# Router logits from the unscaled input, and state space tiles paired across row groups with one PSUM bank each

**Profiler page.** One profiled execution on the slowest core, in us unless ns is written; L12 is line 12 of the kernel. 1 busy time (PEld: TensorE's weight loads), 2 busy tenths in 40 slices (PEclk: granted clock), 3 DMA queues, 4 the chain that ended last, 5 costly groups with the idle time before them and its releaser, 6 DMA issues.

```text
span 2117.5 us, 29525 instructions
## 1 busy us (share of the span) xinstructions
PE 1964.9 (93%) x11984; PEld 1719.5 (81%) x11984; DVE 1379.1 (65%) x1908; ACT 1069.9 (51%) x1575; POOL 0.2 (0%) x4
## 2 busy tenths in 40 slices
PE   7996999999999989998998999979997699899997
PEld 5886677777777769997887999869997577799996
DVE  3635899999999966654334655436555995165552
ACT  3232889888888864443334444344444221254442
POOL 0000000000000000000000000000000000000000
PEclk9997999999999999999999999989999576999999
DMA  6325799999999955542343555235542000545520
GB/s 238 117 90 209 297 362 359 366 357 364 364 366 352 369 227 184 187 167 68 123 130 149 190 188 182 84 119 196 187 165 105 15 1 20 189 159 188 188 79 20
DMA packets 45662, 408.71 MB, mean 193 GB/s; under 512 B 4801, under 2 KB 10433, under 8 KB 11345
## 3 DMA queue, kind: packets, MB, share of 16 engines
q1 hardware_dynamic: 40688, 398.86, 50.3%
q10 hardware_dynamic: 4832, 7.90, 1.2%
HBM read 405.66 MB, written 1.08 MB: 192 GB/s over the span
## 4 chain that ended last, share of the span: by engine, by line
PE 69%; DVE 26%; ACT 3%; issue 1%; DMA 0%; DVEq 0%; ACTq 0%; SPq 0%
PE wk L1495 24%; DVE ws_moe L1014 15%; PE acc L1473 12%; PE wk L357 7%; PE wk L968 3%; PE wk L1751 3%; PE wk L363 2%; PE wk L919 2%; PE wk L312 2%; PE acc L885 2%; DVE rstd L284 1%; PE acc L709 1%; PE acc L1780 1%; DVE sq L1081 1%; DVE xp_moe L1036 1%
## 5 line engine op out<-in xcount | busy, mean ns | idle before, releaser
L1014 DVE TENSOR_TENSOR ws_moe<-ring,ws_moe 128x1024 fp32r<-128x1024 f32 x384 | 447.2, 1214 | 4.6 <-ACT ws_moe L1007 4.4
L1007 ACT ACTIVATE ws_moe<-ring 128x1024 fp32r<-128x1024 f32 x384 | 384.7, 1051 | 5.1 <-PE wk L968 2.1
L1495 PE MATMUL wk<-hx,gu 128*128 128x256 f32 x2112 | 277.2, 289 | 4.8 <-DVE hx L1511 4.5
L1495 PEld LDWEIGHTS wk<-hx,gu 128*128 128x128 f32 x2112 | 265.8, 195 | 10.1 <-DVE hx L1511 6.7
L968 PE MATMUL wk<-ws_moe,xp_moe 128*128 128x512 f32 x1024 | 269.5, 405 | 1.5 <-issue 1.5
L1473 PE MATMUL acc<-hh_ffn,dn_ffn 128*128 128x256 f32 x2112 | 267.1, 283 | 0.0
L1495 PE MATMUL wk<-hx,gu_ffn 128*128 128x256 f32 x2112 | 260.6, 283 | 0.0
L1473 PEld LDWEIGHTS acc<-hh_ffn,dn_ffn 128*128 128x128 f32 x2112 | 259.5, 192 | 0.0
L1495 PEld LDWEIGHTS wk<-hx,gu_ffn 128*128 128x128 f32 x2112 | 256.6, 192 | 0.0
L1452 ACT ACTIVATE hT<-hT 128x256 f32<-128x256 f32 x88 | 36.9, 419 | 370.5 <-DVE hT L1527 370.5
L968 PEld LDWEIGHTS wk<-ws_moe,xp_moe 128*128 128x128 f32 x1024 | 187.9, 189 | 43.6 <-issue 2.6
(11 more groups left out here) (334 smaller groups left out, 2446.1 us busy)
## 6 DMA issues: line engine op xcount, KB each, us to landing
ring<-in_u_moe SPq DMA_DIRECT2D x129, 1536.0 KB, 8.4
ring<-in_u_ffn SPq DMA_DIRECT2D x88, 1536.0 KB, 6.2
ring<-in_u_qkv SPq DMA_DIRECT2D x12, 1024.0 KB, 5.1
ring<-in_u_ple SPq DMA_DIRECT2D x8, 1280.0 KB, 5.5
ring<-in_u_in SPq DMA_DIRECT2D x9, 1024.0 KB, 5.1
ring<-in_u_glu SPq DMA_DIRECT2D x8, 1024.0 KB, 5.0
ring<-in_u_out SPq DMA_DIRECT2D x4, 1024.0 KB, 4.7
ring<-in_u_o SPq DMA_DIRECT2D x4, 1024.0 KB, 4.9
```

Source lines behind the costliest of these rows:

```text
L1007: e.activation(WS[:, n % NWS, 0, :], piece(x), ACT.Copy).then_inc(s.m_hi, 1)
L1014: e.tensor_tensor(WS[:, n % NWS, 1, :], piece(x), WS[:, n % NWS, 0, :].bitcast(F32), SUB).then_inc(s.m_lo, 1)
L1495: m = e.matmul(b[:, a * T:(a + 1) * T], gu_of(c, f)[:, x, a * 1024 + k * 128:a * 1024 + (k + 1) * 128], HX[:, y, k, :], start=k == 0 and a ...
```

**Old kernel.**

| what | value |
|---|---|
| time, median of 3 runs | 2118.27 us (2115.51 to 2120.81) |
| the profiled execution | 2119.32 us, span 2117.5 us |
| TensorE busy | 1964.9 us (93%) |
| VectorE busy | 1379.1 us (65%) |
| ScalarE busy | 1069.9 us (51%) |
| chain that ended last | PE 69%, DVE 26%, ACT 3%, issue 1% |
| mean granted TensorE clock | 0.947 of full speed |

**Computes.**

```python
def rmsnorm(x, g):
    return x * lax.rsqrt(jnp.mean(x * x, axis=-1, keepdims=True) + EPS) * g

# router, for h = rmsnorm(x, ffn_norm_g)
lg = h @ w_router_group + b_group                # 4 groups, the best one is taken
p_group = softmax(lg)[g_sel]
le = (h @ w_router_expert + b_expert)[g_sel]     # 8 experts of that group
le_top, e_loc = lax.top_k(le, 2)
gates = p_group * softmax(le_top)
# every chosen expert: (silu(h @ w_gate) * (h @ w_up)) @ w_down, times its gate, added to x

# state space block: 64 groups of 16 channels, 64 complex states each
bu = einsum('gph,bcgh->bcgp', b_bar, u)          # drive
xs = associative_scan(a_bar, bu)                 # recurrence over time
y = einsum('ghp,bcgp->bcgh', c, xs).real + d * u
z = gelu(y) @ w_glu + b_glu                      # then the gated linear unit
```

**Modification.** The router's matmuls now take `xT` before the norm, with the gain multiplied into the router's weights once, early. The sums run between them. The root of the mean square is turned token by token into a column of 128 partitions by a matmul, and its reciprocal `rc` scales logits and `h2`. ScalarE applies only the gain to `hT`. The transposes stand ahead of the ranking, the exponentials' results are read after the choice of experts, several small VectorE operations are merged, and three of the first eight splits stand behind the router's operations.
In the state space block a step takes tiles 2m and 2m+1. Each tile's drive has a bank of its own (two pairs of banks in turn), and the matmuls of the two tiles alternate. The small product `CB` goes to the accumulator's fourth bank.

```diff
         def moe_pe(e):
-            sums_pe(e, "ffn")
-            h_tile(e, "ffn")
...
+            def logits(j):
+                x_pair(e, "mix", j)
+                for k in range(2 * j, 2 * j + 2):
+                    for q in range(2):
+                        m = e.matmul(bl[:, q * 36:(q + 1) * 36], xT[:, k, q * 128:(q + 1) * 128], wr[:, k, :], start=k == 0 and q == 0,
+                                     stop=k == 7, skip_group_check=True)
...
+            logits(0)
+            for j in range(1, 4):
+                logits(j)
+                sums_of(j - 1)
+            sums_of(3)
+
+            bank_read(e, K("norm", "ffn"))
+            b = bank_in(e, K("root"))
             for q in range(2):
-                for k in range(8):
-                    m = e.matmul(b[:, q * 36:(q + 1) * 36], hT[:, k, q * 128:(q + 1) * 128], wr[:, k, :], start=k == 0, stop=k == 7)
+                m = e.matmul(b[:, 2 * q:2 * q + 2], rstd[:, norms("ffn") % 2, q * 128:(q + 1) * 128], cs("ident", 0, 2), start=True, stop=True)
             m.then_inc(s.filled, 1)
...
         def moe_act(e):
             split_hi(e, *parts[0:3])
             squares_act(e, "ffn", "mix")
+
+            def gained(k):
+                e.activation(hT[:, k, :], xT[:, k, :], ACT.Copy, scale=sm("ffn_g", k, k + 1)).then_inc(s.xg, 1)
+
+            gained(0)
+            gained(1)
+            split_hi(e, *parts[3:5])
             root(e, "ffn")
-            e.activation(shift[64:128, :], cs("ident", 64, 128)[64:128, :], ACT.Copy).then_inc(s.m_shift, 1)
-            split_hi(e, *parts[3:NWS])
+            for k in range(2, 8):
+                gained(k)
             e.wait_ge(s.gex, 1)
             e.activation(gex, gex, ACT.Exp).then_inc(s.gexd, 1)
...
+                    e.activation(h2[:, q, hf * 512:(hf + 1) * 512], b[:, :], ACT.Copy, scale=rc[:, q:q + 1]).then_inc(freed[k % 4], 1)
...
         def moe_dve(e):
-            scaled(e, "ffn", hT, xT, sm("ffn_g"))
-            split_lo(e, *parts[3:NWS])
+            split_lo(e, *parts[3:5])
             router_dve(e)
-            choose(e, 0)
-            gather_lo(e, 0, 0, wkt[2])
-            gather_lo(e, 0, 1, wkt[3])
+            split_lo(e, *parts[5:6])
+            for hf, i in enumerate(first_banks):
+                gather_lo(e, 0, hf, wkt[i])
+                split_lo(e, *parts[6 + hf:7 + hf])
...
         def tile_of(m, x):
-            return 8 * (m // 4) + m % 4 + 4 * x
+            return 2 * m + x
...
+        def drives(m):
+            return wk[:, 2 * (m % 2):2 * (m % 2) + 2, 0:T].rearrange("p x (z t) -> p x z t", z=2)
 
         def drive_pe(e, m):
...
+            if m >= 2:
+                e.wait_ge(s.vfree, m - 1)
+            v = drives(m)
+            for z, (Bz, aBz) in enumerate(((Bre, aBre), (Bim, aBim))):
+                for w, odd in ((aBz, 0), (Bz, 1)):
+                    for x in range(2):
+                        k, rr = rows_of(tile_of(m, x))
+                        q = e.matmul(v[:, x, z, :], w[rr, k, :], steps(hT[rr, k, :])[odd], start=z == 0 and not odd, stop=odd == 1,
+                                     skip_group_check=True)
+            q.then_inc(s.vfull, 1)
...
-                    if x == 0:
-                        e.wait_ge(s.W, m + 1)
-                    X = xx[m % 3]
+                e.wait_ge(s.W, m + 1)
+                for x, i, even, odd in two:
                     e.matmul(odd, Cre[:, i, :], X[:, x, 0, :], start=False, stop=False, skip_group_check=True)
+                for x, i, even, odd in two:
                     e.matmul(odd, nCim[:, i, :], X[:, x, 1, :], start=False, stop=True, skip_group_check=True)
```

In `router_dve` the loops over the four groups become single operations with broadcast operands:

```diff
-            for g in range(4):
-                ohg = goh[:, :, g:g + 1].broadcast_to([128, 2, 8])
-                own(e.tensor_tensor(comb[:, :, 8 * g:8 * g + 8], c8, ohg, MUL))
...
+            e.tensor_tensor(by_group(M), all_groups(both), ohg, MUL).then_inc(s.M, 1)
...
+            own(e.tensor_tensor(by_group(comb), all_groups(c8), ohg, MUL))
```

More of the change, by code:

```diff
@@ L106 @@
     "E gl_in gl cum expN glc expE mixed vz S P nrm qz gm "
-    "logits gex gexd e2 e2d M flag late h2 sel m_hi m_lo m_used m_gl m_fold m_sil m_act m_tr m_mh m_mhl "
+    "logits wrg xg rc gex gexd e2 e2d M flag late h2 sel m_hi m_lo m_used m_gl m_fold m_sil m_act m_tr m_mh m_mhl "
     "m_last m_yl m_y m_gat m_xh m_xl m_gt m_G m_comb m_shift "
@@ L150, in program @@
         acc = ctx.enter_context(nc.psum_tensor("acc", [128, 4, 512], F32))
-        wkt = [ctx.enter_context(nc.psum_tensor(f"wk{i}", [128, 512], F32)) for i in range(4)]
+        wk = ctx.enter_context(nc.psum_tensor("wk", [128, 4, 512], F32))
+        wkt = [wk[:, i, :] for i in range(4)]
         acc3 = acc[:, :, :].rearrange("p b (h t) -> p (b h) t", t=T)
@@ L826, in program @@
         m2, oh2, e2, p1, p2 = R[:, :, 35:36], R[:, :, 36:44], R[:, :, 44:45], R[:, :, 45:46], R[:, :, 46:47]
+        picked = Sel[1][:, 0, 0, :].rearrange("p (a e g) -> p a e g", a=2, e=8)
         c8, both, mtop = R[:, :, 48:56], R[:, :, 64:72], R[:, :, 95:96]
         norms.then("ffn")
-        K.then(("norm", "ffn"), "logits", "rank", *[("h2", q, hf) for q in range(2) for hf in range(2)])
+        K.then("logits", ("norm", "ffn"), "root", *[("h2", q, hf) for hf in range(2) for q in range(2)], "rank")
         before_moe = [sum(1 for k in K.place.values() if k % 4 == i) for i in range(4)]
+        rank_bank = K("rank") % 4
+        first_banks = [i for i in range(4) if i != rank_bank][1:]
         parts = [(u, i) for u in range(NH + 1) for i in range(6) if (i < 4 or u > 0) and (i >= 4 or u < NH)]
@@ L923, in moe_pe @@
         def moe_pe(e):
-            sums_pe(e, "ffn")
-            h_tile(e, "ffn")
             wr = by_k(sm("w_r"))
-            b = bank_in(e, K("logits"))
+            bl, bs = bank_in(e, K("logits")), bank_in(e, K("norm", "ffn"))
+            e.wait_ge(s.wrg, 1)
+            def logits(j):
[4 more added lines that the diff above has]
+                                     stop=k == 7, skip_group_check=True)
+                if j == 3:
+                    m.then_inc(s.filled, 1)
@@ new lines, in sums_of @@
+            def sums_of(j):
+                e.wait_ge(s.sqk, 4 * sq_at("ffn") + j + 1)
+                for i in range(2 * j, 2 * j + 2):
+                    m = e.matmul(bs[:, 0:T], cs("onesD"), sq[:, i, :], start=i == 0, stop=i == 7)
+                if j == 3:
+                    m.then_inc(s.filled, 1)
+            logits(0)
[5 more added lines that the diff above has]
+            b = bank_in(e, K("root"))
@@ L935, in moe_pe @@
[L935 to L940, removed]
+            for hf in range(2):
+                for q in range(2):
                     b = bank_in(e, K("h2", q, hf))
+                    e.wait_ge(s.xg, 4 * hf + 4)
@@ L944, in moe_pe @@
                     m.then_inc(s.filled, 1)
-            for i in range(4):
-                e.wait_ge(freed[i], before_moe[i])
-            gather_pe(e, 0, 0, wkt[2])
-            gather_pe(e, 0, 1, wkt[3])
+            b = bank_in(e, K("rank"))
+            e.wait_ge(s.M, 1)
+            e.matmul(b[:, 0:64], cs("before"), M.rearrange("p a n -> p (a n)"), start=True, stop=False, skip_group_check=True)
+            e.matmul(b[:, 32:64], cs("ones"), M[:, 0, :], start=False, stop=True, skip_group_check=True)
+            e.matmul(b[:, 64:96], cs("ones"), M[:, 0, :], start=False, stop=False, skip_group_check=True)
+            e.matmul(b[:, 64:96], cs("ones"), M[:, 1, :], start=False, stop=True, skip_group_check=True).then_inc(s.filled, 1)
+            for i in range(4):
+                if i != rank_bank:
+                    e.wait_ge(freed[i], before_moe[i])
+            for hf, i in enumerate(first_banks):
+                gather_pe(e, 0, hf, wkt[i])
+            e.wait_ge(freed[rank_bank], before_moe[rank_bank])
             e.wait_ge(s.m_shift, 1)
@@ L1085, in moe_act @@
             squares_act(e, "ffn", "mix")
+            def gained(k):
[3 more added lines that the diff above has]
+            split_hi(e, *parts[3:5])
             root(e, "ffn")
-            e.activation(shift[64:128, :], cs("ident", 64, 128)[64:128, :], ACT.Copy).then_inc(s.m_shift, 1)
-            split_hi(e, *parts[3:NWS])
+            for k in range(2, 8):
+                gained(k)
             e.wait_ge(s.gex, 1)
             e.activation(gex, gex, ACT.Exp).then_inc(s.gexd, 1)
[L1091 to L1094, removed]
+            split_hi(e, *parts[5:6])
+            e.wait_ge(s.rc, 1)
+            for hf in range(2):
+                for q in range(2):
                     k = K("h2", q, hf)
                     b = bank_out(e, k)
-                    e.activation(h2[:, q, hf * 512:(hf + 1) * 512], b[:, :], ACT.Copy).then_inc(freed[k % 4], 1)
-            gather_hi(e, 0, 0, wkt[2])
-            gather_hi(e, 0, 1, wkt[3])
+                    e.activation(h2[:, q, hf * 512:(hf + 1) * 512], b[:, :], ACT.Copy, scale=rc[:, q:q + 1]).then_inc(freed[k % 4], 1)
+                if hf == 0:
```

(83 more changed lines are left out.)

59 lines of the change are left out of this document (22 added, 37 removed).

**Predicted.** Different engines were taken to bound the two changed stretches: the router's chain of waits, and VectorE then TensorE in the state space loop. 2118.3 - 11 - 6 + 1 gave about 2102 us, range 2092 to 2112.

**Outcome.** Faster: a run takes 1.0% less time than it did.

The change makes the kernel faster by 21.3 us: 2095.56 us against 2116.89 us, medians of four runs each, a ratio of 0.9899 (95% interval 0.9879 to 0.9919). The four runs with the change lie within 2.3 us (2094.55 to 2096.80), those of before within 7.6 us (2113.26 to 2120.81). That second spread turns out to matter.

A forecast was written before the change was run, and what follows sets the result against it.

The forecast's parts named there:

- The router, forecast 11 us: Output projection to gather: earlier logits and a shorter path to the gather, less some given back, estimated at 11 us gained.
- the logits 6 us earlier: Router: logits from the unscaled input no longer wait for the norm, ready near 185 us rather than 191.
- the path from there to the gather 6 us shorter: Router, logits to gather: fewer VectorE steps, exponentials off the path, earlier transposes and copies take about 6 off 15.3 us.
- 1 or 2 us given back: Router: ScalarE, which gets the gains, and three splits moved behind the router may cost 1 or 2 us.
- The earlier start: Experts behind the router: VectorE busy 256.89 of 260 us, work unchanged, so the gain comes through whole; DMA busy 0.94.
- The loop, forecast 6 us: State space loop: overlapping matmul pairs bring TensorE below VectorE's 6.4 to 6.8 us a step; 6 us taken as gain.
- The mis-sized term: End of the state space loop: 1.5 us gained in the last products, beside near 5.5 us over the slow steps.
- the case without overlap: State space loop: if the matmul pairs don't overlap, nothing is gained there.
- Seven steps of 8.50 instead of 6.44 us: State space loop: TensorE sets about the last seven steps at 8.50 us, VectorE the others at 6.44; near 5.5 us gained.
- the counter-case of 2125 us: Low clock without overlap makes all sixteen loop steps 8.5 us, some 16 us more; router gain mostly lost; slower: 0.03.
- The clock behind the loop: Gated linear unit behind the loop: fewer TensorE busy periods may leave it at the low clock, about 1 us lost.

**Why the prediction was right, and which terms were off.**

**The main cause.** The kernel is 21.3 us faster (2095.56 against 2116.89 us) because two stretches that hold up everything behind them got shorter: the router's, from the end of the output projection to the first expert matmul, from 36.8 to 25.2 us, and the state space loop from 115.6 to 104.9 us in the two traces. The traced run of before was 2.4 us slower than its median, so the two add up to 22.2 us. The router's part held in both sessions that timed it alone: it took off 14.4 us in one (2095.81 against 2110.19 us) and 9.8 us in the other, on another chip (2104.39 against 2114.16 us). The loop's part depends on the granted TensorE clock: on top of the router's part it brought 8.4 us in the second of these (2104.39 to 2095.96 us, the old loop at 115.7 us in its trace); in the first it brought nothing by itself (2109.50 against 2110.19 us), where the old loop took 105.5 us in the one trace that has it.

**The router, forecast 11 us: 11.5 us in the trace.** The forecast had the logits 6 us earlier, the path from there to the gather 6 us shorter, and 1 or 2 us given back. The trace has 7.9 us in the first (16.16 to 8.24 us behind the projection), 6.6 us in the second (15.33 to 8.75 us), and 3.0 us given back between the start of the gather and the first expert matmul (5.29 to 8.25 us). That the sum came out so near is in part luck: one term was 2 us too small and the loss at least 1 us too small. Putting the norm ahead of the logits again made this stretch 7.6 us longer, about 1 us of it since ScalarE's splits then stood ahead of the root, and the kernel about 10 us slower (an estimate), so the logits from the unscaled input are the larger part.

**Half of the earlier logits is the clock, which the forecast did not name.** Before, TensorE waited 5.64 us for the scaled input, and the logits' 32 issues then took 7.04 us at the granted clock 0.50. Without the wait they took 3.33 us at 1.00. So 3.7 of the 7.9 us are the same matmuls at the other clock level, and the rest is the wait that is gone. With the norm put ahead again, TensorE waited 6.74 us and they took 7.04 us at 0.50 once more.

**What was given back had another cause than forecast.** The forecast blamed ScalarE's new work and the moved splits. The trace shows the gather's 32 issues take 6.65 us instead of 3.84, at the granted clock 0.50 (1.2 GHz), after TensorE had idled for 3.1 of the 5.3 us of the expert choice. With idle time filled by 29 unused transposes the clock stayed at 1.00 (2.4 GHz), the gather took 3.81 us, the stretch 22.2 us and the kernel 2093.25 us. The Trainium skill says on the page "TensorE: Matmul & The Clock Gate", in Part 1, that "the default state is throttled, and activity releases the throttle"; the filled kernel's gather at 3.81 us agrees. How much is lost varies: in six traces with the new router and no filling the gather took 5.15 to 6.65 us, and with the old router, where it took 3.84 us in two traces, it took 6.13 us in a third.

**The earlier start came through whole.** The experts' stretch was forecast to keep its length, bound by VectorE, with DMA at 0.94 as the risk. It took 567.5 us after and 568.7 us before.

**The loop, forecast 6 us: 10.7 us in the trace.** The forecast was that matmuls of a step's two tiles, in different groups of rows or columns of the array, overlap and bring TensorE below VectorE's pace. That was right. At the clock 0.50 the 16 drive issues of a step took 3.7 us before and 2.08 us after; groups of four output issues in two column groups start 0.43 us apart, and 0.85 us with the same order and banks but both tiles in the same rows. TensorE was busy 67.88 us in the new loop instead of 109.40, and VectorE alone paces it at 6.44 us a step. The Trainium skill's page "TensorEngine Tiling (Array Packing)" says under "Key Properties" that different tiles of the array can load weights and multiply in parallel; the traces agree. The Trainium skill's page "PSUM — Partial Sum Buffer" says, under "PSUM bank collisions raise a hardware error", that different row tiles must not access one bank at the same time, which the bank each respects; no run here shows it.
The change also lets the matmuls of the two tiles alternate; with each tile's matmuls issued together the drive took 3.10 us and the loop 104.5 us in its one trace, so the order was not needed for the time there.
The mis-sized term is the end of the loop. From the last step's first VectorE operation to the first matmul of the gated linear unit it took 11.9 us before (1776.7 to 1788.6) and 7.9 after (1755.0 to 1762.9), 4.0 us less, where 1.5 us had been forecast. The steps themselves gave 6.7 us (103.7 to 97.0) where 5.5 had been; the forecast had also taken 1 us off for the case without overlap.

**Two sums of the forecast don't follow from its own rows.** Seven steps of 8.50 instead of 6.44 us would be 14.4 us, not 5.5. The smaller figure was nearer, as VectorE doesn't lose the whole difference at each of TensorE's slow steps: it waited for the drive three times only, 6.4 us in all. In the counter-case of 2125 us, sixteen steps of 8.50 us are 136 us, 20 us more than the loop of before and not 16, and with most of the router's gain gone the kernel would have been above 2130 us. Half of that case came true: TensorE did hold the clock 0.50 through the whole new loop, but with the overlap it cost nothing there.

**What the forecast did not see.** It took the old loop's 8.50 us steps from one trace as if they belonged to the code. The old code took 105.5, 109.9, 115.6 and 115.7 us in four traces, with the clock falling in the middle each time and returning sooner or later. In the first of them, at 105.5 us, VectorE never waited for the drive, and there was next to nothing to gain. With the router's change alone, ten runs from 2095.12 to 2106.80 us line up with a mean granted clock from 0.958 down to 0.950. The range of 2092 to 2112 us held the time, but the traces can't say that 6 or 10 us would be there in every session. What sets the moment at which the clock returns stays open.

**The clock behind the loop, forecast as 1 us lost: 1.3 us.** The new loop leaves TensorE at 0.50, and the 12.1 us behind it had 0.83 in the mean, against 1.00 before.

**Still open.** The new state space part with the old router took 2109.50 us against 2110.19 us. Its loop took 104.9 us, and its router stretch 39.5 us with a gather of 6.13 us, mostly at 0.50, instead of the 36.8 us traced before. The kernel before has no trace from that session, so how these two add up to nothing there is argued, not shown.

**What to carry to other kernels.**

Where a linear operation follows a norm, run it on the unnormalized input and scale its small result: here that took some 7 us off a stretch of 33 us that everything behind it waits for, 3.7 us of it because the matmuls no longer ran at the low clock behind a wait. Matmuls that use 32 rows or 32 columns of the array are worth pairing in different groups, with a bank each as here. Where TensorE only just keeps up with another engine, this can take the granted clock out of the time: the new loop took 104.9 us at the clock 0.50, the old one 105.5 to 115.7 us. What it is worth differs by session, here from nothing to 8.4 us. Before a saving is read off a low-clock stretch, take several traces: one code's loop differed by 10.2 us here.

**What the runs showed of the hardware that was not expected.**

- The same loop code, with the same TensorE work (545 matmul issues recorded in each full-loop view), took 105.5 us at a mean granted clock of 0.71 and 115.7 us at 0.62. Two medians of one and the same kernel, on two chips, were 2095.81 and 2104.39 us. The chip alone is not shown to be the reason: another kernel had medians of 2110.19 and 2114.40 us in two sessions on one chip.
- Work whose result nobody reads made a stretch shorter: 29 transposes of 3.5 us together took 3.0 us off the router's stretch (25.2 to 22.2 us), as they kept the clock at 1.00 for the gather. The kernel took 2093.25 us, against 2095.56 and 2095.96 us without them in other sessions.
- Tiles in different groups overlap in part without alternating: the 16 drive issues took 3.10 us tile by tile, 2.08 us in turn, and 3.7 us one after the other in the same rows, all at 0.50.
